# Fourteen weight rests of the first block, moved from GpSimd to VectorE

## The chip, the cores and the metric

The kernel runs on one core of a Trainium2 chip. The metric is the time of one execution on the device, in microseconds (us). Three runs of the kernel before the change gave 1178.1, 1179.83 and 1179.93 us (median 1179.83). TensorE (PE in the profile) multiplies, VectorE (DVE), ScalarE (ACT) and GpSimd (POOL) work element by element, and SyncE (SP) issues most of the loads.

## The reference, cut to what matters

```python
def first_block(x, c, ...):
    mod = jax.nn.silu(c) @ w_ada + b_ada
    shift1, scale1, gate1, shift2, scale2, gate2 = jnp.split(mod, 6, axis=-1)
    h = rms_norm(x, norm1_w) * (1.0 + scale1) + shift1
    proj = h @ w_in
    q, k, v, cb, cc, cx, iq, ik, iw = jnp.split(proj, offs, axis=-1)
    q = rms_norm(q by heads, q_norm_w); k = rms_norm(k by heads, k_norm_w)
    y_attn = dsa_attention(q, k, v, iq, ik, iw)
    ...
    x = x + gate1 * (y_mix @ w_out)
    x = x + gate2 * peer_ffn(rms_norm(x, norm2_w) * (1.0 + scale2) + shift2)

def dsa_attention(q, k, v, iq, ik, iw):      # L = 256, topk = 64
    rel = relu(einsum('bqhd,bsd->bqhs', iq, ik))
    score = einsum('bqhs,bqh->bqs', rel, iw) * idx_scale      # the "index sums"
    _, sel = top_k(where(causal, score, -inf), topk)          # the "choice of keys"
    return softmax(q . k[sel]) @ v[sel]
```

A second block of two layers follows, which the change does not touch.

## The kernel before, in words

There are 256 tokens (two tiles of 128) and a width of 1024. The first block's products are written out by hand, in one fixed order for each engine; semaphores join them, and every engine takes its own instructions in the order written.

**Weights in two parts.** A projection weight comes from memory in units of 256 columns (1 MB) into a ring of four places (`wring`). A unit is cut into two *pieces* of 128 columns. For each piece ScalarE writes a rounded copy (`whi`, function `split_hi`, profile line L633, "the cast"), and another engine writes what the rounding left out (`wlo`, `split_lo`, L640, "the rest"). TensorE multiplies three times per chunk (`by_parts`, L1288 to L1290) and asks for a piece's rest before its first product (`split_wait`). `whi` and `wlo` have four places, so the cast of piece n waits until TensorE is done with piece n - 4. SyncE's next load into a ring place waits for the rests of the unit that lay there.

The 32 pieces, in TensorE's order: 0 to 3 make q, 4 to 7 k, 8 to 11 v, 12 to 15 cc, 16 to 19 cx, 20 to 23 cb, 24 to 31 the output projection. Pieces 2 and 3 lie in a unit with a place of its own (`rows` in the trace); pieces 4 and 5 come with unit 5, the first unit loaded into a ring place after the index projections have left it.

The string `LO_1` says who makes each rest ("d" VectorE, "p" GpSimd). VectorE calls `low_to(n)`, which makes all rests up to piece n - 1; ScalarE calls `round_to(n)`, the same for the casts.

**TensorE's order around the change.** q0 (piece 0); the index products (L1391), whose six results ScalarE passes through a relu (L980); q1 to q3; k0 to k3; the sums of q's squares (L1404, `qk_sums(0)`); v (8 and 9 together, then 10 and 11); the sums of k's squares (`qk_sums(1)`); cc0 and cc1 (pieces 12, 13); a transposition of 1/|k| (L1413, waits for VectorE's reciprocals); cc2; its spread; cc3; the attention products. A result sits in one of two banks, and TensorE waits before it writes a bank that ScalarE still has to empty:

```python
            if j == 0 and b >= BATCH + 2:
                last = SEATS_1[first - 1][2]
                who = OWN_1[last - 1]
                pe.wait_ge({"a": taken_act, "d": taken_dve}[who], OWN_1[:last].count(who))
```

By the seats this means that q3 waits until ScalarE has taken q0 and q1 out (`take`, L968 and L969).

**VectorE's order.** Two rests; five *modulation tiles* (`ada_dots`, L1759: a row of `w_ada` times silu(c)), the index sums (L1838, L1841, L1844: for each of eight heads one instruction of 128x128 and one of 128x256), the choice of keys (eight rounds of L1849 and L1852, then L1855 and L1858), then a wait for the square roots of q's and k's norms (`qk_std`, from ScalarE's `qk_root`, L993, which follows `qk_sums(1)`), the reciprocals (L1865 to L1869), five more modulation tiles, the scaling of k (L1875), and from piece 16 on the rests again.

**The cast ahead of a load.** A cast of a unit's first piece waits for that unit's load:

```python
            if PIECES_1[n].column == 0:
                w_wait(act, PIECES_1[n].unit)
            before = [k for k, z in enumerate(PIECES_1) if z.place <= PIECES_1[n].place - PRING]
            if before:
                act.wait_ge(proj, DONE_1[before[-1]])
            nc.scalar.copy(parts(n)[0], piece_of_unit(n)).then_inc(w_hi, 1)
```

Of the kernel before, what the change touches and what calls it, by code (L numbers as in the profile page):

```python
# [26 lines left out]
KC = D // P  # L27
HEADS, DH = 8, 64
# [15 lines left out]
ADA_RING, FIRST_RING = 5, 8  # L44
# [64 lines left out]
def pieces(units):  # L109

    out, place = [], 0
    for n, (name, at, width, chunks) in enumerate(units, BATCH):
        for j in range(width // P):
            out.append(Piece(n, j * P, chunks, place))
            place += 1
    return out
# [20 lines left out]
WARM = (5, 2, 2)  # L137
ADA_AFTER = {4: range(16, 21), 7: (21, 22), 8: (23, 24), 9: (25, ), 13: range(26, 29), 18: range(29, 34), 22: (34, ), 20: (35, ), 25: (36, 37), 27: (38, 39)}
PIECES_1 = pieces(UNITS_1[BATCH:MIX_UNITS])
LO_1 = "d" * 2 + "p" * 14 + "d" * 16  # L140
HELD = 4
assert len(LO_1) == len(PIECES_1)
def ada_column(n):

    return n if n >= 2 * KC else n // 2 + (KC if n % 2 == 0 else 0)


def ada_place(n):

    if n < 2 * KC:  # L150
        return n % FIRST_RING, n // FIRST_RING, n - FIRST_RING if n >= FIRST_RING else None
    place, turn = (n - 2 * KC) % ADA_RING, (n - 2 * KC) // ADA_RING
    return place, 2 * KC // FIRST_RING + turn, n - (ADA_RING if turn else FIRST_RING)
# [124 lines left out]
def heads_of(t):  # L278

    return range(HEADS) if t == 0 else WIDE_HEADS  # L280


def banks_done(t, h):

    return h // 4 + 1 if t == 0 else 2 + WIDE_BANKS.index(h // 2) + 1


def head1(h):

    return 2 * (h % 4) + h // 4  # L290
# [22 lines left out]
def build(nc, a, out):  # L313
    ctx = ExitStack()
    with ctx:
# [3 lines left out]
        def sem(name):  # L319
            return ctx.enter_context(nc.semaphore(name))  # L320
# [152 lines left out]
        def full(ap):  # L473
            return ap.bitcast(F32)
# [22 lines left out]
        h_scaled = sem("h_scaled")  # L497
        proj = sem("proj")
        w_hi = sem("w_hi")
        w_lo = {"d": sem("w_lo_dve"), "p": sem("w_lo_pool")}  # L500

        h_split, mix_hi, mix_split = sem("h_split"), sem("mix_hi"), sem("mix_split")
        xh_ready, x_split = sem("xh_ready"), sem("x_split")
# [105 lines left out]
        def parts(n):  # L609

            piece = PIECES_1[n]
            return [z[:, piece.place % PRING, 0:piece.chunks * P].rearrange("p (k n) -> p k n", n=P) for z in (whi, wlo)]
# [8 lines left out]
        def piece_of_unit(n):  # L621
            piece = PIECES_1[n]
            return w_slot(piece.unit)[:, :, piece.column:piece.column + P]

        def split_hi(act, n):
# [9 lines that stand above are left out]
        def split_lo(eng, who, n):  # L635

            assert LO_1[n] == who
            eng.wait_ge(w_hi, n + 1)
            hi, lo = parts(n)
            eng.tensor_tensor(lo, piece_of_unit(n), full(hi), ALU.subtract).then_inc(w_lo[who], 1)  # L640

        def split_wait(eng, n):

            eng.wait_ge(w_lo[LO_1[n]], LO_1[:n + 1].count(LO_1[n]))

# [21 lines left out]
        def layer_part(kind, l, p):  # L667

            width = P if UNITS_2[p // 2][0] == "columns" else 512
            r = ring_place(l, p)  # L670
            if r is not None:
                z = {"hi": whi, "lo": wlo}[kind][:, r % PRING, :]
            elif p < FIRST_OWN + 2:
                q = p - FIRST_OWN
                z = {"hi": yh, "lo": yl}[kind][:, 4 * q:4 * q + 4, :].rearrange("p c t -> p (c t)")
            else:
                z = spare[kind][p - FIRST_OWN - 2]
            return z.rearrange("p (k n) -> p k n", n=width)

        def layer_raw(l, p):  # L680

            slot = wring[:, raw_turn(N1 + l * N2 + p // 2) % RING, :]
            if UNITS_2[p // 2][0] == "columns":
                return slot.rearrange("p (k n) -> p k n", n=2 * P)[:, :, p % 2 * P:(p % 2 + 1) * P]
            return slot.rearrange("p (k n) -> p k n", n=512)[:, 2 * (p % 2):2 * (p % 2) + 2, :]
# [16 lines left out]
        def layer_lo(dve, l, *pieces):  # L702

            for p in pieces:
                dve.wait_ge(w_hi, len(LO_1) + SPLIT_ORDER.index((l, p)) + 1)
                dve.tensor_tensor(layer_part("lo", l, p), layer_raw(l, p), full(layer_part("hi", l, p)), ALU.subtract).then_inc(w_lo["d"], 1)  # L706

        def wait_lo(eng, l, p):

            eng.wait_ge(w_lo["d"], LO_1.count("d") + SPLIT_ORDER.index((l, p)) + 1)  # L710

# [29 lines left out]
        def probs(buf, t, h):  # L741
            s = (t + 1) * P
            return buf[t][:, h * s:(h + 1) * s]
# [106 lines left out]
        def _(pool):  # L850
# [22 lines left out]
                pool.affine_select(out=keep[t], in_=keep[t], compare_op=ALU.is_ge, fill=LOW, base=t * P,  # L873
                                   pattern=[[-1, (t + 1) * P]], channel_multiplier=1).then_inc(const_ready, 1)

            for n in range(2, 16):
                split_lo(pool, "p", n)

            pool.wait_ge(par_loaded, 48)
            pool.affine_select(out=wsT[:, :, :], in_=wsT[:, :, :], compare_op=ALU.is_ge, fill=0.0, base=0,  # L880
                               pattern=[[0, LAYERS * 4], [1, P]], channel_multiplier=-1).then_inc(const_ready, 1)
# [6 lines left out]
            for g in range(NT * EXPERT_HEADS):  # L888
                pool.wait_ge(routed, g + 1)
                for j in range(PICKS):  # L890
                    n = g * PICKS + j
# [30 lines left out]
        def _(act):  # L922
# [15 lines left out]
            def round_to(n):  # L938

                for k in range(rounded[0], n):  # L940
                    split_hi(act, k)
                rounded[0] = n
# [19 lines left out]
            def take(dst, width=T, sq_to=None):  # L962

                m = taken[0]
                taken[0] += 1
                chunk_wait(act, m)
                if sq_to is not None:
                    nc.scalar.activation(sq_to, chunk_out(m, width), ACT.Square).then_inc(qk_sq, 1)  # L968
                nc.scalar.copy(dst, chunk_out(m, width)).then_inc(taken_act, 1)  # L969
# [2 lines left out]
                take(iqT[:, c, :])  # L972
            take(ikT)
            take(iw[:, :, :].rearrange("p n h -> p (n h)"), width=NT * HEADS)
            round_to(3)

            for n, b in enumerate((0, 1, *(2 + w for w in WIDE_BANKS))):
                act.wait_ge(idx_raw, n + 1)
                dst = relu[0][:, b * 512:(b + 1) * 512] if b < 2 else relu[1][:, (b - 2) * 512:(b - 1) * 512]
                nc.scalar.activation(dst, aux[:, b, :], ACT.Relu).then_inc(idx_relu, 1)  # L980
            round_to(4)
            for c in range(4):
                take(qn[:, c, :], sq_to=sq[:, c, :])
                if c % 2:
                    round_to(c + 5)
            for c in range(4):
                take(kn[:, c, :], sq_to=sq[:, 4 + c, :])
# [761 lines left out]
        def _(dve):  # L1749
# [3 lines left out]
            def ada_dots(lo, hi):  # L1753

                for n in range(lo, hi):
                    place, turn, _ = ada_place(n)
                    dve.wait_ge(ada_loaded[place], 16 * (turn + 1))
                    tile = ada[:, place, :]
                    v.tensor_tensor_reduce(tile, tile, cbc, 1.0, 0.0, ALU.mult, ALU.add,  # L1759
                                           mod[:, ada_column(n):ada_column(n) + 1]).then_inc(ada_used, 1)  # L1760
# [35 lines left out]
            lowered = [0]  # L1796

            def low_to(n):

                for k in range(lowered[0], n):  # L1800
                    split_lo(dve, "d", k)
                lowered[0] = n
# [22 lines left out]
            for c in range(KC):  # L1825
                h_low(c)
            low_to(2)
            ada_dots(2 * KC, 2 * KC + ADA_RING)

            dve.wait_ge(taken_act, 6)  # L1830
            dve.wait_ge(const_ready, 12)
            for n in range(HEADS):
                for t in range(NT):
                    h = heads_of(t)[n]
                    dve.wait_ge(idx_relu, banks_done(t, h))
                    w, r = iw[:, t, head1(h):head1(h) + 1], probs(relu, t, h)
                    if n == 0:
                        chain.mark(v.tensor_scalar(score[t], r, w, None, ALU.mult))  # L1838
                    else:
                        chain.wait(back=1)  # L1840
                        chain.mark(v.scalar_tensor_tensor(score[t], r, w, score[t], ALU.mult, ALU.add))  # L1841
            for t in range(NT):
                chain.wait(back=1)
                chain.mark(v.scalar_tensor_tensor(score[t], score[t], IDX_SCALE, keep[t], ALU.mult, ALU.add))  # L1844

            for n in range(TOPK // 8):
                for t in range(NT):
                    chain.wait(back=1)
                    chain.mark(v.max(top8[:, t, :], score[t] if n == 0 else left[t]))  # L1849
                for t in range(NT):  # L1850
                    chain.wait(back=1)
                    chain.mark(v.match_replace(left[t], top8[:, t, :], score[t] if n == 0 else left[t], LOW))  # L1852
            for t in range(NT):
                chain.wait(back=1)
                chain.mark(v.tensor_tensor(keep[t], score[t], left[t], ALU.is_gt))  # L1855
# [4 lines left out]
            def by_head(z):  # L1860

                return z.rearrange("p (t c s) -> p t s c", c=HC, s=2)

            dve.wait_ge(qk_std, 2)
            chain.mark(v.reciprocal(inv_q[:, :, :].rearrange("p t (s c) -> p t s c", s=2), by_head(qk_root_[:, 0, :])))  # L1865
            v.reciprocal(inv_k[:, :], qk_root_[:, 1, :]).then_inc(qk_inv, 1)
            chain.wait()
            chain.mark(v.tensor_scalar(inv_q[:, :, :], inv_q[:, :, :], ATT_SCALE, None, ALU.mult))
            chain.mark(v.tensor_tensor(qk_weight[:, :], cols[:, Q_W:Q_W + 1], cols[:, K_W:K_W + 1], ALU.mult))  # L1869
            ada_dots(2 * KC + ADA_RING, 2 * KC + 2 * ADA_RING)  # L1870
            dve.wait_ge(inv_k_spread, 1)
            chain.wait()
            for b in range(2):
# [9 lines left out]
                                                      ALU.add, ALU.max, smax[:, t, h:h + 1]))  # L1883
                chain.wait()

            lowered[0] = 16
            low_to(20)
            ada_dots(2 * KC + 2 * ADA_RING, 3 * KC + ADA_RING)
            ada_bias(2 * KC, 3 * KC)
# [484 lines left out]
```

## Time and profile before

| what | value |
|---|---|
| median of three runs | 1179.83 us |
| the profiled execution | 1179.42 us, span 1177.5 us |
| TensorE busy | 1049.6 us (89%) |
| VectorE busy | 847.9 us (72%) |
| ScalarE busy | 433.2 us (37%) |
| GpSimd busy | 304.5 us (26%) |
| DMA | 390.36 MB, mean 332 GB/s |

The profiled execution took 1.92 us more than its span, and 0.41 us less than the median. The stretch of the change is about 40 to 100 us of the span: ahead of it lies the load of the first weights, behind it the rest of the first attention, then from about 182 us the experts, and the two layers of the second block. Busy shares over the whole span say little about these 60 us; they are read below in their own rows.

### The profile page before, as it was taken

To read this page: it belongs to the slowest core of one execution; us is meant where nothing else is said; L and a number is where in the kernel's file an instruction comes from. 1 tells how busy PE (TensorE), PEld (TensorE's weight loads), DVE (VectorE), ACT (ScalarE), POOL (GpSimd) and SP (SyncE) were. 2 spreads that over 40 slices of the span, in tenths; PEclk is the share of its full clock that TensorE was granted. 3 is DMA by queue.
4 is the path that set the end of the run, shared out by engine and by line. 5 is a ranking of instruction groups with operands and counts; after the bars stand their busy time and mean duration, and the time that the engine had idled before them with its cause. 6 is when DMAs were issued, how large, how long until landed. Compare 5 with 4: busy or idle time off the path is not lost.

```text
span 1177.5 us, 18884 instructions
## 1 busy us (share of the span) xinstructions
PE 1049.6 (89%) x7587; PEld 979.1 (83%) x7587; DVE 847.9 (72%) x1787; ACT 433.2 (37%) x913; POOL 304.5 (26%) x303
## 2 busy tenths in 40 slices
PE   8999987999999977878777888878999999999997
PEld 6999986998899877878777778868899888898885
DVE  6998989677667667667776766655755868765776
ACT  3644842123212221222222122212557654476452
POOL 1471005343334333333333343434000000300000
PEclk9999999999999999999998998999999999999999
DMA  9965888999999999999999999999954655455540
GB/s 370 406 228 197 329 298 313 420 421 421 420 420 421 421 421 421 419 422 420 422 421 420 422 420 421 421 420 420 366 203 166 230 210 181 149 209 179 188 169 36
DMA packets 59481, 390.36 MB, mean 332 GB/s; under 512 B 6785, under 2 KB 7809, under 8 KB 15618
## 3 DMA queue, kind: packets, MB, share of 16 engines
q0 software_dynamic: 36864, 268.45, 55.0%
q1 hardware_dynamic: 21056, 120.10, 27.6%
q8 instruction: 60, 0.98, 0.3%
q10 hardware_dynamic: 1474, 0.60, 0.2%
q14 instruction: 27, 0.22, 0.0%
HBM read 388.08 MB, written 1.05 MB: 330 GB/s over the span
## 4 chain that ended last, share of the span: by engine, by line
PE 55%; DMA 29%; DVE 9%; ACT 4%; issue 2%; SPq 0%; DVEq 0%
DMA rows<-in_peer_uv,work 25%; PE aux L1568 20%; PE pj L1611 5%; PE pj L1613 5%; PE pj L1612 5%; PE pj L1288 4%; PE pj L1290 4%; PE pj L1289 4%; PE aux L1547 3%; DMA rows<-in_w_ada 2%; DVE rows L2053 2%; DMA low_pairs<-in_peer_uv,work 1%; DVE rows L1759 1%; ACT work L1144 1%; DVE low_pairs L1770 1%
## 5 line engine op out<-in xcount | busy, mean ns | idle before, releaser
L1568 PE MATMUL aux<-work,rows 128*128 128x128 f32 x2080 | 261.7, 290 | 76.3 <-ACT work L1144 76.3
L1568 PEld LDWEIGHTS aux<-work,rows 128*128 128x128 f32 x2080 | 254.7, 205 | 84.0 <-ACT work L1144 83.8
L1568 PE MATMUL aux<-work,low_pairs 128*128 128x128 f32 x2016 | 238.1, 279 | 28.4 <-ACT work L1144 28.2
L1568 PEld LDWEIGHTS aux<-work,low_pairs 128*128 128x128 f32 x2016 | 232.9, 195 | 32.1 <-ACT work L1144 32.0
L900 POOL DMA_INDIRECT rows<-in_peer_uv,work x130 | 125.6, 966 | 299.6 <-PE aux L1568 231.2
L706 DVE TENSOR_TENSOR wlo<-wring,whi 128x1024 fp32r<-128x1024 f32 x100 | 121.0, 1234 | 77.6 <-ACT whi L700 77.1
L900 POOL DMA_INDIRECT low_pairs<-in_peer_uv,work x126 | 118.5, 940 | 156.0 <-PE aux L1568 151.3
L1139 ACT ACTIVATE work<-work 128x4 f32<-128x4 f32 (+2 forms) x71 | 14.7, 207 | 360.2 <-DVE work L2053 360.2
L1288 PE MATMUL pj<-xh,whi 128*128 128x256 f32 x512 | 147.0, 287 | 0.2
L1290 PE MATMUL pj<-xh,wlo 128*128 128x256 f32 x512 | 145.5, 284 | 0.0
L1289 PE MATMUL pj<-xl,whi 128*128 128x256 f32 x512 | 145.5, 284 | 0.0
L2053 DVE CUSTOM_DVE_ANT_0 low_pairs<-low_pairs,aux 128x1024 f32<-128x1024 f32 x64 | 77.6, 1220 | 55.5 <-DMA low_pairs<-in_peer_uv,work 55.4
L700 ACT CAST whi<-wring 128x1024 fp32r<-128x1024 f32 x100 | 102.3, 1050 | 24.7 <-PE pj L1613 23.5
L2053 DVE CUSTOM_DVE_ANT_0 rows<-rows,aux 128x1024 f32<-128x1024 f32 x64 | 77.1, 1218 | 37.5 <-DMA rows<-in_peer_uv,work 37.2
L1288 PEld LDWEIGHTS pj<-xh,whi 128*128 128x128 f32 x512 | 98.9, 193 | 2.3 <-issue 1.8
L1289 PEld LDWEIGHTS pj<-xl,whi 128*128 128x128 f32 x512 | 99.0, 193 | 0.0
L1290 PEld LDWEIGHTS pj<-xh,wlo 128*128 128x128 f32 x512 | 98.9, 193 | 0.0
L2053 DVE CUSTOM_DVE_ANT_0 rows<-rows,pj 128x1024 f32<-128x1024 f32 x66 | 78.3, 1217 | 19.5 <-DMA rows<-in_peer_uv,work 19.2
L2053 DVE CUSTOM_DVE_ANT_0 low_pairs<-low_pairs,pj 128x1024 f32<-128x1024 f32 x62 | 73.9, 1218 | 24.5 <-DMA low_pairs<-in_peer_uv,work 24.3
L1144 ACT ACTIVATE work<-ident,work 128x128 f32<-128x128 f32 x256 | 82.6, 390 | 22.0 <-DVE work L2060 22.0
L1611 PE MATMUL pj<-whi,xh 128*128 128x512 f32 x192 | 75.9, 395 | 1.3 <-DVE xl L2067 1.3
L1612 PE MATMUL pj<-whi,xl 128*128 128x512 f32 x192 | 74.8, 390 | 0.0
(289 smaller groups left out, 1502.9 us busy)
## 6 DMA issues: line engine op xcount, KB each, us to landing
wring<-in_w SPq DMA_DIRECT2D x76, 1024.0 KB, 4.9
rows<-in_w_ada SPq DMA_DIRECT2D x40, 512.0 KB, 10.1
low_pairs<-in_w_ada SPq DMA_DIRECT2D x1, 4096.0 KB, 13.3
rows<-in_w SPq DMA_DIRECT2D x3, 1024.0 KB, 10.5
rows<-in_peer_uv,work POOLq DMA_INDIRECT x130, 17.4
work<-in_late_rows SPq DMA_DIRECT2D x2, 1024.0 KB, 7.6
xT<-in_gate_rows SPq DMA_DIRECT2D x2, 1024.0 KB, 7.3
rows<-in_norm_rows SPq DMA_DIRECT2D x2, 1024.0 KB, 7.5
```

Source lines behind the costliest of these rows:

```text
L700: nc.scalar.copy(layer_part("hi", l, p), layer_raw(l, p)).then_inc(w_hi, 1)
L706: dve.tensor_tensor(layer_part("lo", l, p), layer_raw(l, p), full(layer_part("hi", l, p)), ALU.subtract).then_inc(w_lo["d"], 1)
L900: pool.indirect_dma_start(out=pair(n), out_offset=None, in_=a["peer_uv"], in_offset=bass.IndirectOffsetOnAxis(ap=expert[g % EXPERTS][:, j: ...
L1144: nc.scalar.activation(diag[:, j, :], ident[:, :], ACT.Copy, scale=weight[g % 2][:, j:j + 1]).then_inc(diag_ready, 1)
L1288: mm(o, w[0], x[0], start=start, stop=False, skip_group_check=skip)
L1289: mm(o, w[0], x[1], start=False, stop=False, skip_group_check=skip)
L1290: return mm(o, w[1], x[0], start=False, stop=stop, skip_group_check=skip)
L1568: ins = mm(peer_sum[t][:, c * P:(c + 1) * P], pair(n)[:, D + c * P:D + (c + 1) * P], diag[:, n % PICKS, :], start=(n % (EXPERT_HEADS * PIC ...
L1611: mm(bank(u), hi[:, k, ts], w_hi_[:, j, :], start=(k == 0), stop=False)
L1612: mm(bank(u), lo[:, k, ts], w_hi_[:, j, :], start=False, stop=False)
L1613: ins = mm(bank(u), hi[:, k, ts], w_lo_[:, j, :], start=False, stop=(k == last))
L2053: v.tensor_tensor_reduce(row, row, h2_tok[g // EXPERT_HEADS], 1.0, 0.0, ALU.mult, ALU.add, dots[g % 2][:, j:j + 1]).then_inc(dotted, 1)
```

## The change

The fourteen rests that GpSimd made (pieces 2 to 15) are made by VectorE. They stand one at a time among its work: two among the first modulation tiles, two among the index sums, five among the rounds of the choice of keys (`LOWS_AMONG_PICKS`: after rounds 1, 3, 5, 6 and 7, counted from 0), one behind the choice, and two and two among the modulation tiles behind the reciprocals. ScalarE's casts of pieces 3 and 4 move ahead of the relus, and those of 5 to 7 come one at a time behind q1, q2 and q3.

```diff
-LO_1 = "d" * 2 + "p" * 14 + "d" * 16
+LO_1 = "d" * 32
+LOWS_AMONG_PICKS = (6, 7, 7, 8, 8, 9, 10, 11)
...
-        w_lo = {"d": sem("w_lo_dve"), "p": sem("w_lo_pool")}
+        w_lo = {"d": sem("w_lo_dve")}
...
-            for n in range(2, 16):
-                split_lo(pool, "p", n)
-
             pool.wait_ge(par_loaded, 48)
...
             take(iw[:, :, :].rearrange("p n h -> p (n h)"), width=NT * HEADS)
-            round_to(3)
+            round_to(5)
...
                 nc.scalar.activation(dst, aux[:, b, :], ACT.Relu).then_inc(idx_relu, 1)
-            round_to(4)
             for c in range(4):
                 take(qn[:, c, :], sq_to=sq[:, c, :])
-                if c % 2:
+                if c:
                     round_to(c + 5)
...
             low_to(2)
-            ada_dots(2 * KC, 2 * KC + ADA_RING)
+            for n in range(2):
+                ada_dots(2 * KC + n, 2 * KC + n + 1)
+                low_to(3 + n)
+            ada_dots(2 * KC + 2, 2 * KC + ADA_RING)
...
+                if n == 2:
+                    low_to(5)
+                if n == HEADS - 1:
+                    low_to(6)
...
                     chain.mark(v.match_replace(left[t], top8[:, t, :], score[t] if n == 0 else left[t], LOW))
+                low_to(LOWS_AMONG_PICKS[n])
...
+            low_to(12)
             dve.wait_ge(qk_std, 2)
...
             chain.mark(v.tensor_tensor(qk_weight[:, :], cols[:, Q_W:Q_W + 1], cols[:, K_W:K_W + 1], ALU.mult))
-            ada_dots(2 * KC + ADA_RING, 2 * KC + 2 * ADA_RING)
+            low_to(14)
+            ada_dots(2 * KC + ADA_RING, 2 * KC + ADA_RING + 2)
+            low_to(16)
+            ada_dots(2 * KC + ADA_RING + 2, 2 * KC + 2 * ADA_RING)
             dve.wait_ge(inv_k_spread, 1)
...
-            lowered[0] = 16
             low_to(20)
```

What the program's order shows, with each instruction's semaphores in brackets. Line numbers of the changed kernel differ by up to nine from those of the kernel before (L640 becomes L641, L980 becomes L978, L633 becomes L634).

ScalarE, from the emptying of the index projections (`take`) to q1; before:

```order
L969 COPY work<-aux 128x16 [waits proj]
L633 CAST whi<-rows 128x1024 [waits own_loaded0]
L980 ACTIVATE rows<-aux 128x512 [waits idx_raw] x6
L633 CAST whi<-rows 128x1024
L968 ACTIVATE low_pairs<-pj 128x256 [waits proj]
L969 COPY work<-pj 128x256
L968 ACTIVATE low_pairs<-pj 128x256 [waits proj]
L969 COPY work<-pj 128x256
L633 CAST whi<-wring 128x1024 [waits proj,w_loaded0]
```

and of the change:

```order
L967 COPY work<-aux 128x16 [waits proj]
L634 CAST whi<-rows 128x1024 [waits own_loaded0]
L634 CAST whi<-rows 128x1024
L634 CAST whi<-wring 128x1024 [waits proj,w_loaded0]
L978 ACTIVATE rows<-aux 128x512 [waits idx_raw] x6
L966 ACTIVATE low_pairs<-pj 128x256 [waits proj]
L967 COPY work<-pj 128x256
L966 ACTIVATE low_pairs<-pj 128x256 [waits proj]
L967 COPY work<-pj 128x256
```

The cast of piece 4, which waits for unit 5's load (`w_loaded0`), stood behind the six relus and behind the taking of q0 and q1 (two instructions each); it now stands ahead of all of them.

VectorE, from the end of the choice of keys on; before:

```order
L1858 TENSOR_SCALAR work<-work 128x128 [waits dve_chain]
L1858 TENSOR_SCALAR work<-work 128x256 [waits dve_chain]
L1865 RECIPROCAL inv_q<-qk_root_ 128x16 [waits qk_std]
L1866 RECIPROCAL inv_k<-qk_root_ 128x16
L1868 TENSOR_SCALAR inv_q<-inv_q 128x16 [waits dve_chain]
L1869 TENSOR_TENSOR qk_weight<-cols 128x1
L1759 ISA rows,mod<-rows 128x1024 [waits ada_loaded0]
```

and of the change:

```order
L1863 TENSOR_SCALAR work<-work 128x128 [waits dve_chain]
L1863 TENSOR_SCALAR work<-work 128x256 [waits dve_chain]
L641 TENSOR_TENSOR wlo<-wring,whi 128x1024 [waits w_hi]
L1871 RECIPROCAL inv_q<-qk_root_ 128x16 [waits qk_std]
L1872 RECIPROCAL inv_k<-qk_root_ 128x16
L1874 TENSOR_SCALAR inv_q<-inv_q 128x16 [waits dve_chain]
L1875 TENSOR_TENSOR qk_weight<-cols 128x1
L641 TENSOR_TENSOR wlo<-wring,whi 128x1024 [waits w_hi] x2
L1756 ISA rows,mod<-rows 128x1024 [waits ada_loaded0]
```

The rest of piece 11 stands ahead of the reciprocals, and the rests of 12 and 13 behind them; so these two now come after the wait for `qk_std`.

## Rows read from the trace of the kernel before

**Rows 1.** The page's first line: span of the profiled execution.

```profile
span 1177.5 us, 18884 instructions
```

**Rows 2.** Waits of PE, 30 to 240 us: total, times, longest.

```profile
PE aux L1413 <- DVE inv_k L1866: 2.4, 1, 2.4
```

**Rows 3.** Timeline of PE: start, duration, instruction, [idle before, releaser].

```profile
51.83 0.28 PE L1288 MATMUL pj<-xh,whi 128*128 128x256 f32 x1
...
66.23 1.84 PE L1404 MATMUL aux<-blk,low_pairs 128*128 128x2 f32 x16
67.94 0.36 PE L1288 MATMUL pj<-whi,xh 128*128 128x256 f32 x1
...
81.24 0.36 PE L1288 MATMUL pj<-xh,whi 128*128 128x256 f32 x1
...
89.65 0.28 PE L1413 MATMUL aux<-ident,inv_k 128*16 128x128 f32 x1 [2.42 <-DVE inv_k L1866]
...
99.31 2.89 PE L1427 MATMUL aux<-work 64*128 64x128 f32 x32
```

**Rows 4.** Windows: stretch, length, busy (count) by engine, granted PE clock, DMA.

```profile
87.00:90.00 3.00, 0.58 (x5) 0.38 (x5) 3.00 (x7) 0.68 (x3) 2.17 (x2) 1.00 0.09 36
90.00:94.00 4.00, 4.00 (x23) 4.00 (x23) 4.00 (x7) 2.11 (x3) 0.00 (x0) 0.57 0.53 157
94.00:97.00 3.00, 3.00 (x25) 2.74 (x25) 2.12 (x5) 0.00 (x0) 0.00 (x0) 1.00 0.93 284
```

**Rows 5.** Timeline of DVE, 48 to 90 us.

```profile
48.64 2.68 DVE L1838 TENSOR_SCALAR work<-rows,work 128x128 f32<-128x128 f32 x2
51.24 17.54 DVE L1841 SCALAR_TENSOR_TENSOR work<-rows,work 128x128 f32<-128x128 f32 x14
68.71 5.04 DVE L1844 SCALAR_TENSOR_TENSOR work<-work 128x128 f32<-128x128 f32 x2
73.67 0.61 DVE L1849 MAX8 top<-work 128x8 f32<-128x128 f32 x2
...
83.07 2.83 DVE L1855 TENSOR_TENSOR work<-work 128x128 f32<-128x128 f32 x2
85.82 3.50 DVE L1858 TENSOR_SCALAR work<-work 128x128 f32<-128x128 f32 x2
89.24 0.24 DVE L1865 RECIPROCAL inv_q<-qk_root_ 128x16 f32<-128x16 f32 x1
...
89.67 1.22 DVE L1759 CUSTOM_DVE_ANT_0 rows<-rows 128x1024 f32<-128x1024 f32 x1
```

**Rows 6.** Groups by line, 0 to 260 us: busy us, mean ns, idle before.

```profile
L640 POOL TENSOR_TENSOR wlo<-wring,whi 128x1024 fp32r<-128x1024 f32 x12 | 29.5, 2477 | 7.7 <-ACT whi L633 7.7
L640 DVE TENSOR_TENSOR wlo<-wring,whi 128x1024 fp32r<-128x1024 f32 x18 | 21.3, 1221 | 4.2 <-ACT whi L633 4.1
...
L1790 DVE SCALAR_TENSOR_TENSOR hT<-xT,gain,rstd 128x128 f32<-128x128 f32 x16 | 4.4, 346 | 0.1
...
L1912 DVE SCALAR_TENSOR_TENSOR low_pairs<-work,cols,low_pairs 128x256 f32<-128x256 f32 x8 | 3.2, 474 | 0.0
```

**Rows 7.** Timeline of SP, the issues of units 5, 6 and 7.

```profile
38.65 1.97 SPq L772 DMA_DIRECT2D wring<-in_w  x3
```

**Rows 8.** DMA issues, 38.6 to 39.2 us: count, KB each, us to landing.

```profile
wring<-in_w SPq DMA_DIRECT2D x1, 1024.0 KB, 10.5
```

**Rows 9.** Timeline of ACT, 40 to 83 us.

```profile
40.75 1.10 ACT L633 CAST whi<-rows 128x1024 fp32r<-128x1024 f32 x1
44.35 3.05 ACT L980 ACTIVATE rows<-aux 128x512 f32<-128x512 f32 x6 [2.50 <-PE aux L1391]
...
49.15 0.38 ACT L968 ACTIVATE low_pairs<-pj 128x256 f32<-128x256 f32 x1 [0.82 <-PE pj L1290]
...
50.21 2.03 ACT L633 CAST whi<-wring 128x1024 fp32r<-128x1024 f32 x2
...
82.11 0.28 ACT L993 ACTIVATE qk_root_<-aux,eps 128x16 f32<-128x16 f32 x1
```

**Rows 10.** Timeline of POOL: the experts' first gather.

```profile
182.47 1.88 POOL L900 DMA_INDIRECT rows<-in_peer_uv,work  x1 [64.83 <-DVE work L2040]
```

## The prediction

> **What bounds the kernel now.** I first read what TensorE waits for. From the first rested product at 40 us until 125 us it has one wait over half a microsecond: 2.42 us, for VectorE's reciprocals [rows 2, 3]. Everything else there is dense: from q3 at 51.83 to the sums of q's squares at 66.23 lie five pieces, 2.88 us each [rows 3]. So this stretch is bound by TensorE, plus one stop. [...]
>
> Next I read why VectorE is late at that stop. Its index sums run from 48.64 to 73.67, 25.0 us for nine pairs of instructions; its two closing pairs from 83.07 to 89.24, 6.2 us; the eight rounds of the choice between them take 9.40, 1.175 each [rows 5]. The same kinds take 0.27 us (128x128, 4.4 / 16) and 0.40 us (128x256, 3.2 / 8) where GpSimd makes no rests [rows 6], 0.67 a pair, so 6.0 and 1.3 us. GpSimd's rests thus cost VectorE about 24 us. The trace shows which instructions suffer: sums and compares do, the rounds do not.
>
> [...]
>
> **The change part by part.** Off GpSimd go fourteen rests, and with them about 24 us of VectorE's time. On VectorE come fourteen rests of 1.22 us (1.18 in a row [rows 6]), 16.5 us. On balance VectorE has some 7 us less to do. But the path is set by what stands ahead of what, in three places.
>
> *Piece 4's cast ahead of the relus.* It waits for unit 5, issued at 38.65 and landed 10.5 us later, at 49.15 [rows 7, 8]. Before, the cast stood behind q1's taking and ran at 50.21, so the wait was never seen [rows 9]. Now ScalarE stands from about 43 to 49.15, and queued behind are six relus and the taking of q0 and q1. Casts take 1.0 (2.03 for two), so the relus start at 50.2 instead of 44.35, and end 3.0 later at 53.2; q0 and q1 (1.1 us, 49.15 to 50.21 before) are out at 54.4 [rows 9]. Nothing in the change brings unit 5 sooner: its issue waits for TensorE, and the modulation tiles ahead of it are asked for as before.
>
> *q3.* TensorE may start q3 only when q1 is out: 54.4 instead of 51.83, a new stop of 2.6 us. That is as long as the old one, so I expect the lower clock again, 1.7 us. q3 to k3 and q's sums (4 x 2.88 + 2.88 + 1.71) then bring TensorE to v at 72.2; at full clock it would be 70.5.
>
> *VectorE up to the rest of piece 9*, which v needs. Tiles and rests 2, 3 are done by about 49.3, so it waits for relus. The third relu (0.5 us each) ends at 51.75, the first pair at 52.2. Two pairs, 1.34: 53.5. Rest 4: 54.7. Five pairs, 3.35: 58.1. Rest 5: 59.3. Scaling pair: 59.9. Seven rounds, 8.22, and rests 6 to 9, 4.72: 72.9. Rests 4 to 7 come about when TensorE asks for them (rest 7 at 67.0). So v starts at max(72.2, 72.9) = 72.9 instead of 67.94 [rows 3]: **+5.0**. The clock lost at q3 hides under VectorE; if VectorE were quicker it would not.
>
> *Rests 12 and 13 behind the square root.* v and k's sums take 13.30 as before: to 86.2. ScalarE takes v out and casts two pieces before its root, which began 0.87 behind the sums and took 0.28 [rows 3, 9]: 87.3. The reciprocal group takes 0.43 [rows 5], rest 12 another 1.22: TensorE starts piece 12 at 89.05, a stop of 2.86. Before, it ran 12 and 13 (5.76) and stopped at their end, arriving at the transposition 8.41 behind the sums; now 2.86 + 5.76 = 8.62: **+0.2**. So the old stop is not removed: VectorE is early at `qk_std`, but the rests that TensorE needs were put behind it. The clock falls as it did, 1.7 on both sides, no difference.
>
> *What costs nothing.* Rests 14 and 15 end at 94.8 (89.05 + 1.18 + two tiles, 2.3, + 2.36; a tile costs about as much as a rest), and piece 14 is wanted at 94.9 with its rest at 93.7; with that cover gone it is a tenth for a tenth. The last three tiles end near 98.3, ahead of the scaling of k, which waits for TensorE's spread after 100. Unit 9's load waits for rest 5 (59.3), lands some 10 us later [rows 8], and its casts stand behind v. GpSimd's earlier mask of 1 us falls among the rounds, which GpSimd does not slow [rows 5].
>
> From the attention products (99.31 before [rows 3]) on, order and waits are as they were, and the experts' gathers wait for VectorE's list, GpSimd idle 64.83 us before the first [rows 10]: I see nothing that absorbs a delay, so it is carried whole.
>
> Sum: 5.0 + 0.2 = 5.2 us. The profiled execution (1179.42; span 1177.5 [rows 1] and 1.92 around it) becomes 1184.6, the median 1185.0. I take 1184.8.
>
> **Bounds.** A pair of sums without GpSimd: at least 0.59 (half a round of four instructions on the same tiles [rows 5]), at most 0.82 (0.346 + 0.474, nothing overlapped [rows 6]). I take 0.67, since the pair alternates two tiles and each waits only for the instruction before the last. Over eight pairs that is -0.6 or +1.2; downward TensorE's 72.2 stops it at -0.7. Lower clock behind q3: from nothing (hidden anyway) to twice 1.7, which puts v at 73.9, +1.0. The closing pairs have no row without GpSimd; between 0.6 and 2.6 us each they end before the root comes, so they cost nothing. Ends: 1184.0 and 1187.
>
> **The rivals.**
> 1. *The clock stays up behind the new second stop.* For it: TensorE goes straight into dense products. Against: so it did before, and fell [rows 4]. 1.7 less: +3.5, 1183.1.
> 2. *Unit 5 is in place when the cast comes*, so relus stay at 44.35 and q3 does not stop. VectorE then starts its sums at 49.3 and reaches rest 9 after 6.0 + 2.4 + 8.2 + 4.7 at 70.6: v +2.7, root +0.2, together 1182.5. Against: 49.15 is a landing read off the trace.
> 3. *VectorE's chain is no bound and the clock stays up at both stops*: q3's 2.6 + 0.2 - 1.7 = +1.1, 1180.7, no change that can be told. It needs VectorE 2.4 us quicker than my rows.
> 4. *The time that GpSimd gives back decides* (the other side). Place: the stop before the transposition; price: the 4.1 us of stop and clock, so 1175.5. It decides if rest 9 is done by 67.94, 12 by 81.24 and 13 by 84.1, and q1 is out by 51.83. For it: 24 us given back against 16.5 added. Against: the cast ahead of the relus, and rest 12 behind a root that itself follows the sums at 81.24, which no free time of VectorE can change.
>
> **How the numbers follow.** Chances: forecast 0.70 (its own range 1183.6 to 1187.5), rivals 0.12, 0.07, 0.06, 0.05. A measurement of this kernel can tell about 0.2%, 2.4 us, from no change. Faster 0.05 (rival 4); the same 0.09 (rival 3 and part of 2); slower 0.86. The range 1182.3 to 1187.5 takes in rivals 1 and 2 and both ends of the bounds, and leaves out about 0.12.
>
> **What would show it.** In the profile after: ScalarE idle about 6 us before the cast of piece 4, with the load as releaser; relus from about 50; TensorE stopped about 2.6 us before q3 for ScalarE, and a granted clock near half behind it; index sums in some 8 us with two rests among them, no pair at 2.5; v near 73; TensorE stopped nearly 3 us before piece 12 for VectorE's rest, and no stop at the transposition; the attention products some 5 us later, and the first gather by as much. I am wrong if unit 5 lands well before 49, if the sums still drag without GpSimd, if v starts near 68 to 70, or if the delay at the attention products is not found again at the gathers.

## The result and the profile after

The changed kernel takes 1185.74 us (median of 5 runs, 1184.4 to 1186.95); the kernel before, run beside it, 1179.83 (median of 5, 1178.1 to 1181.61). The ratio is 1.0050, interval 1.0037 to 1.0064: slower by some 5.9 us. The profiled execution took 1184.40 us where that of before took 1179.42, 4.98 more; its span is 1182.5 [rows 1].

The waits of TensorE (PE) between 36 and 160 us: line and what it waited for, us in total, times, longest. One stop of 2.4 us [rows 2] has become two, of 2.5 and 2.8, and a short one of 0.43 (two waits of 0.7 and 0.3 us at 136 to 141 us are left out; every version has them behind the attention products):

```profile
PE pj L1285 <- DVE wlo L641: 3.2, 2, 2.8
PE pj L1285 <- ACT work L967: 2.5, 1, 2.5
```

TensorE's timeline (start, duration, instruction, idle before and what ended it), at q3, the sums of q's squares, v, the sums of k's squares, piece 12 and the attention products, which answers to [rows 3]:

```profile
54.36 0.55 PE L1285 MATMUL pj<-xh,whi 128*128 128x256 f32 x1 [2.54 <-ACT work L967]
...
70.11 1.84 PE L1401 MATMUL aux<-blk,low_pairs 128*128 128x2 f32 x16
72.38 0.36 PE L1285 MATMUL pj<-whi,xh 128*128 128x256 f32 x1 [0.43 <-DVE wlo L641]
...
83.96 1.84 PE L1401 MATMUL aux<-blk,low_pairs 128*128 128x2 f32 x16
88.56 0.58 PE L1285 MATMUL pj<-xh,whi 128*128 128x256 f32 x1 [2.75 <-DVE wlo L641]
...
103.77 2.89 PE L1424 MATMUL aux<-work 64*128 64x128 f32 x32
```

q3 starts 2.53 us later than before, v 4.44 later, and the attention products 4.46 later. ScalarE's timeline (answering to [rows 9]) has the cause of the first stop: 6.55 us idle until a load lands, the cast of piece 4, and only then the six relus.

```profile
49.14 1.05 ACT L634 CAST whi<-wring 128x1024 fp32r<-128x1024 f32 x1 [6.55 <-DMA wring<-in_w]
50.09 3.03 ACT L978 ACTIVATE rows<-aux 128x512 f32<-128x512 f32 x6
...
86.54 0.28 ACT L990 ACTIVATE qk_root_<-aux,eps 128x16 f32<-128x16 f32 x1
```

VectorE's timeline (answering to [rows 5]): the index sums with a rest among them, then rest 9 (71.07) among the rounds of the choice, a long wait for the root, and rests 12 and 13 behind it.

```profile
50.81 0.29 DVE L1838 TENSOR_SCALAR work<-rows,work 128x128 f32<-128x128 f32 x1 [2.19 <-ACT rows L978]
...
53.27 1.22 DVE L641 TENSOR_TENSOR wlo<-wring,whi 128x1024 fp32r<-128x1024 f32 x1
54.41 3.38 DVE L1841 SCALAR_TENSOR_TENSOR work<-rows,work 128x128 f32<-128x128 f32 x10
...
71.07 1.21 DVE L641 TENSOR_TENSOR wlo<-wring,whi 128x1024 fp32r<-128x1024 f32 x1
...
86.85 0.25 DVE L1871 RECIPROCAL inv_q<-qk_root_ 128x16 f32<-128x16 f32 x1 [10.24 <-ACT qk_root_ L990]
...
87.29 2.35 DVE L641 TENSOR_TENSOR wlo<-wring,whi 128x1024 fp32r<-128x1024 f32 x2
```

Five pairs of sums take 3.38 us, 0.68 each, where GpSimd's rests had stretched them to 2.5 [rows 5]. The 24 us do come back to VectorE: its nine pairs of sums take 6.05 us and its two closing pairs 0.96, where both together took 31.2 [rows 5], and it stands idle for 10.24 us at the root. Nothing waits for it sooner, so they buy nothing. The windows of TensorE (stretch, length, busy and count, granted clock, DMA share, GB/s) show the clock fall behind the second stop, as behind the old one [rows 4]; behind q3's stop it fell to 0.50, too (54 to 56 us).

```profile
86.00:88.00 2.00, 0.00 (x0) 1.00 0.00 0
88.00:90.00 2.00, 1.44 (x6) 0.50 0.00 0
90.00:92.00 2.00, 2.00 (x13) 0.65 0.67 164
92.00:94.00 2.00, 2.00 (x19) 1.00 0.98 397
```

GpSimd's timeline: the delay at the products is found again, to the hundredth, at the experts' first gather (+4.46 against [rows 10]).

```profile
186.93 1.88 POOL L898 DMA_INDIRECT rows<-in_peer_uv,work  x1 [64.83 <-DVE work L2048]
```

### The profile page after: what moved, and what is told of

Same layout as the page of the kernel before. It is cut to its first block, busy times and chain, and to the rows that moved or that the text cites. A ratio compares the mean times of both kernels' runs of the same rounds, so it can differ in the third digit from the quotient of the medians.

```text
span 1182.5 us, 18884 instructions
## 1 busy us (share of the span) xinstructions
PE 1046.9 (89%) x7587; PEld 976.2 (83%) x7587; DVE 837.4 (71%) x1801; ACT 433.0 (37%) x913; POOL 270.5 (23%) x289
## 4 chain that ended last, share of the span: by engine, by line
PE 57%; DMA 29%; DVE 8%; ACT 4%; issue 2%; SPq 0%; DVEq 0%; ACTq 0%
DMA rows<-in_peer_uv,work 25%; PE aux L1565 20%; PE pj L1608 5%; PE pj L1609 5%; PE pj L1610 5%; PE pj L1285 5%; PE pj L1287 4%; PE pj L1286 4%; PE aux L1544 3%; DVE rows L2061 2%; DMA low_pairs<-in_peer_uv,work 1%; DMA rows<-in_w_ada 1%; DMA wring<-in_w 1%; ACT work L1141 1%; PE aux L1359 1%
## 5 line engine op out<-in xcount | busy, mean ns | idle before, releaser
L1565 PE MATMUL aux<-work,rows 128*128 128x128 f32 x2080 | 256.9, 287 | 76.2 <-ACT work L1141 76.2
L1565 PEld LDWEIGHTS aux<-work,rows 128*128 128x128 f32 x2080 | 249.8, 201 | 83.8 <-ACT work L1141 83.7
L2061 DVE CUSTOM_DVE_ANT_0 low_pairs<-low_pairs,aux 128x1024 f32<-128x1024 f32 x64 | 77.6, 1220 | 54.4 <-DMA low_pairs<-in_peer_uv,work 53.5
L1610 PE MATMUL pj<-wlo,xh 128*128 128x512 f32 x192 | 74.8, 390 | 0.0
```

The costliest lines, as they stand in the source:

```text
L1565: ins = mm(peer_sum[t][:, c * P:(c + 1) * P], pair(n)[:, D + c * P:D + (c + 1) * P], diag[:, n % PICKS, :], start=(n % (EXPERT_HEADS * PIC ...
L1610: ins = mm(bank(u), hi[:, k, ts], w_lo_[:, j, :], start=False, stop=(k == last))
L2061: v.tensor_tensor_reduce(row, row, h2_tok[g // EXPERT_HEADS], 1.0, 0.0, ALU.mult, ALU.add, dots[g % 2][:, j:j + 1]).then_inc(dotted, 1)
```

## The experiments

My theory: the time is lost by order, that is by the cast of piece 4 ahead of the relus, rest 9 too late for v, and rests 12 and 13 behind the wait for the root. The rival: the amount of work on VectorE, or a slower stretch elsewhere. Each ratio is to the kernel before, timed beside it, and a time "under the changed kernel" compares what each is above its own kernel before (5.91 us for the changed kernel); "the gather" is the experts' first gather, 182.47 before and 186.93 after the change.

**One: the cast at its old place.**

```diff
-            round_to(5)
+            round_to(4)
             for n, b in enumerate((0, 1, *(2 + w for w in WIDE_BANKS))):
                 ...
+            round_to(5)
             for c in range(4):
```

> The changed kernel with one line moved: ScalarE casts piece 4 behind the six relus (as before the change) and ahead of the taking of q0 and q1; VectorE's order stays. Theory (order costs, not amount): relus from about 44.2, index sums from 48.7 without waiting, q3 without a stop, piece 9's rest and v at 69.7 instead of 72.4; the stop of 2.75 us before piece 12 stays. So 2.7 us less than the changed kernel: about 1183.0 against 1185.7. Rival (VectorE simply has fourteen rests more to do, wherever they stand): no difference, 1185.7, v still near 72.

Measured: 1184.24 us (1183.2 to 1186.03), ratio 1.0036 (1.0024 to 1.0049), 1.4 us under the changed kernel, with intervals that overlap. In its trace q3 does not stop, and v starts 3.00 us earlier (2.7 expected), but with a longer stop of its own, and a lower clock behind it that the changed kernel did not have there. TensorE's timeline at v and its windows:

```profile
69.38 0.55 PE L1286 MATMUL pj<-whi,xh 128*128 128x256 f32 x1 [1.03 <-DVE wlo L641]
...
68.00:70.00 2.00, 0.97 (x7) 0.83 0.02 8
70.00:72.00 2.00, 2.00 (x11) 0.50 0.92 254
72.00:74.00 2.00, 2.00 (x16) 0.82 0.64 270
```

From v to the sums of k's squares it is 13.04 us (69.38 to 82.42), where the changed kernel, at a clock of 1.00, takes 11.58 (72.38 to 83.96). So of the 3.00 us 1.46 are lost again, and piece 12 starts 1.54 earlier. The gather is only 0.10 earlier. TensorE's windows behind the same stop of 2.75 us show why: the clock stays low for about twice as long as in the changed kernel.

```profile
86.00:88.00 2.00, 0.98 (x4) 0.59 0.00 0
88.00:90.00 2.00, 2.00 (x12) 0.50 0.51 86
90.00:92.00 2.00, 2.00 (x11) 0.50 0.94 397
92.00:94.00 2.00, 2.00 (x14) 0.70 0.95 336
```

From piece 12 to the attention products it is 16.65 us here (87.02 to 103.67), 15.21 in the changed kernel (88.56 to 103.77), and 13.94 in experiment two (87.08 to 101.02), where the clock stays at 1.00. So the lower clock costs 2.7 us here and 1.3 in the changed kernel: another 1.44 us lost, which leaves the 0.10. The cast's share is shown at v, where it is worth 3.00 us. In this execution the clock took nearly all of it back; what of the 1.4 us between the medians is the cast's is not shown.

**Two: rests 12 and 13 ahead of the wait for the root.**

```diff
-            low_to(12)
+            low_to(14)
             dve.wait_ge(qk_std, 2)
             ...
-            low_to(14)
```

> The changed kernel with the rests of pieces 12 and 13 ahead of VectorE's wait for the square roots instead of behind it. Theory: VectorE idles there for 10 us anyway, both rests are done by 85.1, TensorE goes from k's sums straight into piece 12, no stop before the transposition, and the granted clock stays at 1.00: 2.75 + 1.4 = 4.1 us less than the changed kernel, about 1181.6; v still at 72.4. Rival (fourteen rests too many for VectorE): the two rests only push the reciprocals, a stop of about 2.4 us comes back at the transposition, 1185.7.

Measured: 1182.11 us (1180.78 to 1184.73), ratio 1.0021 (1.0011 to 1.0031), 3.5 us under the changed kernel (4.1 expected). Piece 12 starts at 87.08 without a stop, and the gather is at 184.20, 2.73 earlier. TensorE's timeline has stops at q3, of 2.33 us, and at v, of 1.02 (and one of 0.34 at 66.45), then the sums of k's squares and the attention products:

```profile
54.22 0.36 PE L1285 MATMUL pj<-xh,whi 128*128 128x256 f32 x1 [2.33 <-ACT work L967]
...
72.29 0.36 PE L1285 MATMUL pj<-whi,xh 128*128 128x256 f32 x1 [1.02 <-DVE wlo L641]
...
85.37 1.84 PE L1401 MATMUL aux<-blk,low_pairs 128*128 128x2 f32 x16
...
101.02 2.89 PE L1424 MATMUL aux<-work 64*128 64x128 f32 x32
```

TensorE's windows have a second result: the clock does not fall behind the longer of the two, but behind the shorter.

```profile
54.00:56.00 2.00, 1.78 (x15) 1.00 1.05 396
...
72.00:74.00 2.00, 1.71 (x13) 0.93 0.49 74
74.00:76.00 2.00, 2.00 (x12) 0.50 0.95 393
76.00:78.00 2.00, 2.00 (x14) 0.72 0.61 127
```

v starts at 72.29, as in the changed kernel (72.38), though TensorE lost no clock on the way. So rest 9 on VectorE sets v's start, and the clock lost at q3 was hidden under it, as predicted. The clock lost behind v is not hidden: from v to the sums of k's squares it is 13.08 us here and 11.58 in the changed kernel. Without these 1.50 us the gather would be 4.2 earlier and not 2.73, by an estimate from these rows; the expectation had 4.1.

**Three: both mends**, that is the edits of one and two together.

> Both edits together. Theory: the two terms add, 6.8 us less than the changed kernel, about 1178.9, that is 0.9 under the kernel before: v 1.8 us later than before, and the old stop with its clock loss (4.1 us at most) gone. Rival: as the changed kernel, 1185.7; or the terms overlap and only the larger one counts, 1181.6.

Measured: 1179.6 us (1178.06 to 1182.89), ratio 1.0002 (0.9991 to 1.0014): the loss is gone, with all fourteen rests still on VectorE. The one wait left between 36 and 130 us is at v, for the rest of piece 9; the clock behind it is 0.53 and 0.62 from 70 to 74 us, which the expectation (0.9 us under the kernel before) did not have, and the gather is at 181.19.

```profile
PE pj L1286 <- DVE wlo L641: 1.0, 1, 1.0
```

**Four: the kernel before, with rests 14 and 15 alone moved** from GpSimd to VectorE, behind the reciprocals. These two were GpSimd's part in the stretch of VectorE's two closing pairs.

```diff
-LO_1 = "d" * 2 + "p" * 14 + "d" * 16
+LO_1 = "d" * 2 + "p" * 12 + "d" * 18
...
+            lowered[0] = 14
+            low_to(16)
             ada_dots(2 * KC + ADA_RING, 2 * KC + 2 * ADA_RING)
```

> The kernel before, with only the rests of pieces 14 and 15 moved from GpSimd to VectorE, right behind the reciprocals; casts and all else as before. Theory (the old stop came from VectorE's closing pairs held up by GpSimd's last rests): GpSimd ends at 83.3, the closing pairs take 1.2 us instead of 6.2, the reciprocals are done by about 85, the transposition at 87.0 has no stop and the clock stays up: 2.4 + 1.7 = 4.1 us less than before, 1175.7. Rival (rests on VectorE cost TensorE time wherever they stand): the stop moves to piece 14, whose rest ends at 86 to 87, and the time stays at 1179.8 or rises.

Measured: 1177.39 us (1174.86 to 1180.8), ratio 0.9979 (0.9969 to 0.9988). VectorE's timeline: the reciprocals start at 84.86 instead of 89.24, so TensorE does not stop at the transposition (87.23), the clock stays at 1.00, and the gather is 3.96 earlier than before.

```profile
68.64 2.82 DVE L1844 SCALAR_TENSOR_TENSOR work<-work 128x128 f32<-128x128 f32 x2
...
80.75 2.96 DVE L1855 TENSOR_TENSOR work<-work 128x128 f32<-128x128 f32 x2
83.63 1.31 DVE L1858 TENSOR_SCALAR work<-work 128x128 f32<-128x128 f32 x2
84.86 0.24 DVE L1865 RECIPROCAL inv_q<-qk_root_ 128x16 f32<-128x16 f32 x1
...
85.29 2.36 DVE L640 TENSOR_TENSOR wlo<-wring,whi 128x1024 fp32r<-128x1024 f32 x2
```

The expectation was missed in two places. The closing pairs take 4.1 us (80.75 to 84.86) and not 1.2, and the time falls by 2.3 us and not 4.1. GpSimd's timeline shows what still ran beside these pairs, rests 12 and 13, and its mask of 1.28 us follows at 83.38:

```profile
78.62 4.81 POOL L640 TENSOR_TENSOR wlo<-wring,whi 128x1024 fp32r<-128x1024 f32 x2 [4.90 <-ACT whi L633]
```

And of the 4.38 us by which the reciprocals are earlier, 2.32 were there when the closing pairs began (80.75 instead of 83.07): the scaling pair ahead of the rounds took 2.82 us instead of 5.04 [rows 5], and up to there the edit changes nothing. So the stop is gone, but what share of the 4.38 us the two moved rests have is not shown, and the kernel before has one profile only, which can't say how its scaling pair varies.

**Five: the changed kernel's second stop filled with work**, by matmuls whose results nobody uses.

```diff
             qk_sums(1)
+            pe.wait_ge(idx_relu, 6)
+            for _ in range(22):
+                mm(aux[:, 5, 0:T], ident[:, :], xT[:, 0, :], start=True, stop=True)
             whole(h_in, 2)
```

> The changed kernel with 22 matmuls of 256 columns (results not used) put on TensorE between the sums of k and piece 12, so that its 2.75 us stop there is filled with work and its length is kept. If the lower clock behind that stop comes from the idle time, the clock stays at 1.00 from 88 to 92 us, the attention products come about 1.5 us earlier than at 103.77 us, and the time is about 1184.3 us where the changed kernel has 1185.7. If the clock falls for another reason, or if the time lost to it is hidden behind VectorE, the products stay at 103.8 and the time at 1185.7. Extra work that reaches past the end of rest 12 (88.5 us) would cost up to 0.3 us.

Measured: 1192.3 us (1190.39 to 1193.2), ratio 1.0097 (1.0081 to 1.0112). I had the size of the filling wrong: each of these products runs as two halves (44 instructions in the trace for the 22 written), 0.22 us apart at a clock of 1.00, and they held TensorE from 87.30 to 97.0, far past rest 12, as the group of their line says:

```profile
L1409 PE MATMUL aux<-xT,ident 128*128 128x256 f32 x44 | 9.7, 381 | 0.0
```

What it still shows is that from 84 to 104 us the clock is 1.00 throughout.

**Six: the kernel before with the casts' new order alone.** GpSimd keeps its rests. Besides the casts of pieces 3 and 4 only that of piece 6 comes earlier.

> The kernel before with ScalarE's new order of casts alone: the cast of piece 4 ahead of the relus, those of pieces 6 to 8 one place earlier; GpSimd keeps its fourteen rests. By the theory that this cast waits for unit 5's landing and stops TensorE ahead of q's last chunk: a stop of about 2.5 us at 52 us, relus that end about 2.5 us later, the index sums of VectorE too, and the root and piece 12 with them; k's sums end 2.5 us later than at 79.7, or 4 us if the clock falls behind the stop: 1182.3 to 1183.7 us. By the rival that the later casts give time back, or that GpSimd's slow rests bound the stretch anyway: 1179.7 within 0.8.

Measured: 1181.55 us (1178.69 to 1183.08), ratio 1.0011 (1.0000 to 1.0022). Neither number was met. q3 stops for 2.33 us as expected, yet the gather comes 1.09 earlier than before. The timeline of VectorE shows what I had not thought of:

```profile
53.32 11.14 DVE L1840 SCALAR_TENSOR_TENSOR work<-rows,work 128x128 f32<-128x128 f32 x14
64.38 0.61 DVE L1843 SCALAR_TENSOR_TENSOR work<-work 128x128 f32<-128x128 f32 x2
...
76.38 0.41 DVE L1857 TENSOR_SCALAR work<-work 128x128 f32<-128x128 f32 x2
84.97 0.25 DVE L1864 RECIPROCAL inv_q<-qk_root_ 128x16 f32<-128x16 f32 x1 [8.18 <-ACT qk_root_ L992]
```

With other times for the casts, GpSimd's rests fall otherwise: it pauses 2.15 us before the three that it makes from 55.19 to 62.6, as its timeline says,

```profile
55.19 7.40 POOL L640 TENSOR_TENSOR wlo<-wring,whi 128x1024 fp32r<-128x1024 f32 x3 [2.15 <-ACT whi L633]
```

so that three rests fall beside the fourteen sums, where in the kernel before six did (51.37 to 67.84). The sums take 11.14 us instead of 17.54 [rows 5], and the closing compares, now over before GpSimd's last four rests begin at 81.01, 2.14 and 0.41 instead of 2.83 and 3.50. VectorE is in time for the root, and the stop at the transposition goes (0.4 us are left at the attention products). So the cast's stop is real, and so is a gain against it, which the changed kernel has no use for. The profiled execution (1179.34) is among the lowest of the twelve, of which nine lie between 1180.6 and 1183.1; whether those lost clock behind q3, no trace of mine says.

**Seven: both mends, and the rests of pieces 8 and 9 one round earlier.**

```diff
-LOWS_AMONG_PICKS = (6, 7, 7, 8, 8, 9, 10, 11)
+LOWS_AMONG_PICKS = (6, 7, 7, 8, 9, 10, 10, 11)
```

> The changed kernel with both mends (cast of piece 4 at its old place, rests 12 and 13 ahead of the root's wait) and the rests of pieces 8 and 9 one round of MAX8 and MATCH_REPLACE earlier, about 65 and 67 us. By the theory that only what stands ahead of what costs time: no stop of TensorE ahead of v (1.0 us in the version with both mends), no lower clock behind it (about 1.7 us), attention products at 95.3 us instead of 98.0, time 1176.9 us, with all fourteen rests on VectorE. By the rival that the rests' 17 us on VectorE are themselves on the path: the rounds end later, the root and the masks with them, and the time stays at 1179.6 within 0.8.

Measured: 1177.25 us (1176.03 to 1179.16), ratio 0.9972 (0.9963 to 0.9982). Of the one short wait for a rest that is left, the waits of TensorE say:

```profile
PE pj L1286 <- DVE wlo L641: 0.2, 1, 0.2
```

The clock is 1.00 in every window from 48 to 108 us, and TensorE's timeline has the attention products 8.22 earlier than in the changed kernel:

```profile
95.55 2.89 PE L1425 MATMUL aux<-work 64*128 64x128 f32 x32
```

This and experiment four are faster than both kernels, and can't be told from each other. VectorE does all fourteen rests here, so the amount that it has to do costs no time that these runs can tell.

**Eight: five's filling, shorter and of another kind** (the edit against five).

```diff
-            for _ in range(22):
-                mm(aux[:, 5, 0:T], ident[:, :], xT[:, 0, :], start=True, stop=True)
+            for _ in range(20):
+                mm(aux[:, 5, 0:T], xh[:, 0, 0:P], xh[:, 0, :], start=True, stop=True)
```

> The changed kernel with 20 matmuls of 256 columns on h's halves (results not used; of the kind that takes 0.12 us each at full clock, where the 44 halves of the first filling took 9.7 us) between the sums of k and piece 12: 2.4 us of work in a stop of 2.75 us. By the theory that the lower clock behind this stop follows from the idle time: clock 1.00 from 88 to 92, attention products 1.5 us earlier than the changed kernel's 103.77, time 1184.3 us (1183.9 to 1184.8). By the rival that the loss comes without the idle time too, or is hidden: products at 103.8, time 1185.7 within 0.6.

Measured: 1184.53 us (1183.48 to 1186.53), ratio 1.0046 (1.0030 to 1.0062), 0.8 us under the changed kernel; in the profiled execution the gather is at 185.70, 1.23 earlier. The 0.12 us that the expectation has for one product is what the traces show: the 20 products stand as 20 instructions in TensorE's timeline, the first from 85.68 and the last from 88.0, 0.12 us apart, as those of piece 12 are behind them (from 88.80, 88.92 and 89.04).

```profile
85.68 2.63 PE L1409 MATMUL aux<-xh 128*128 128x256 f32 x20
```

Of the stop ahead of piece 12 0.26 us are left. The windows of TensorE stay at 1.00, also from 88 us on:

```profile
88.00:90.00 2.00, 1.74 (x15) 1.00 0.00 0
90.00:92.00 2.00, 2.00 (x19) 1.00 0.69 201
```

The reciprocals (86.86) come when they did, so the wait for rest 12 stays: the 1.23 us are the clock's share of that stop. By the times alone it can't be told from the changed kernel (1.0046 and 1.0050, intervals that overlap) nor from the rival; the windows and the gather of this one execution decide it.

## Why the prediction was right

The time came out 0.9 us above the forecast of 1184.8, inside its own range, and by the steps that were named. That the profile's 4.98 us lie so near to the sum of 5.2 is partly luck: its terms up to the attention products came to 4.46, and the rest of the program added 0.5.

- **Piece 4's cast.** Unit 5 landed at 49.14 (49.15 read off), ScalarE stood 6.55 us, the relus began at 50.09 (50.2). That the cast makes the stop is shown by its going in experiment one and by its coming in six, with the casts' order alone.
- **q3.** A stop of 2.54 (2.6), and the clock at 0.50 behind it. Its price was put at 1.7, an estimate from the old stop (0.57 in the 4 us behind it [rows 4], 4 x 0.43), and measured 1.3: from q3 to the sums of q's squares it is 15.75 us (54.36 to 70.11), and 14.46 in experiment six (54.32 to 68.78), where the clock stayed up. That this loss is hidden under VectorE is shown by experiment two, where it did not occur and v started at the same time.
- **v waits for rest 9: the term of +5.0 measured +4.4.** Rest 9 ended at 72.28 and not 72.9, by small pieces along the whole chain: the first two pairs ended at 53.36 for 53.5, the scaling pair at 59.47 for 59.9, and the rest of the 0.6 us was in the rounds and rests, each starting up to 0.1 us before the one ahead of it has ended (rest 9 ends at 72.28, the MAX8 behind it starts at 72.20). The order of the two bounds was as worked out: v waited 0.43 for VectorE.
- **Rests 12 and 13 behind the root: the term of +0.2 measured -0.1.** From the end of k's sums (88.56 - 2.75 = 85.81) to the attention products it is 17.96 us, and was 18.07 before [rows 3]; the 0.1 left to 4.46 lies in v and the sums. The stop was 2.75 (2.86). The clock was lost on both sides, within the pieces now and behind the transposition before, but not 1.7 on each: 1.3 now (worked out at experiment one), and 1.6 before (9.66 us from the transposition to the attention products [rows 3], 8.10 in experiment four). Experiment two gives what the order costs against its mend, 3.5 us; eight says that 1.2 of the stop's price is clock.
- **The rest of the program is rigid**: the delay at the products, 4.46, is that of the gather. From there to the end it is 995.6 us (995.0 before); in the profiled executions of all versions 995.0 to 996.5, so that 4.98 at the end, and not 4.46, lies within what this part varies by.
- **The medians differ by 5.9**, 0.9 more than the profiles: the changed kernel's profiled execution is the fastest of its five, 1.34 under their median, and that of before is 0.41 under its own. In all versions the time against that of before is 0.2 to 2.3 us worse than the gather's. The profiled execution of before, whose 995.0 from the gather on is the shortest of all, may have lost more at its stop than its usual run; that is argued, not shown.

Of the rivals, the first (clock up) did not happen in this execution, but would have changed little at q3 and 1.2 at piece 12. The second fell with the landing at 49.14. The third fell with v's wait for rest 9 and the low clock behind both stops. The fourth did not happen in the changed kernel, but its prize of 4.1 us (the stop of 2.4 and the 1.7 of lower clock behind it) is there: in experiments four and seven the gather comes 3.96 and 3.76 earlier than before. In time it is 2.3 and 3.1 us, 1177.4 and 1177.3 (I had 1175.5), and both need another order than the change's. For the first only two of the fourteen rests had to leave GpSimd.

## What to carry to other kernels

Before work is moved from a slow engine to one with room, ask at each place where it is put what that engine waits for there: an instruction that TensorE needs, queued behind a wait that it does not need, costs its lateness whatever is free elsewhere. Here rests 12 and 13 behind the wait for the root cost 3.5 us (experiment two), while VectorE stood idle for 10.24. The same holds for the conversion ahead of it, as for a cast that was moved ahead of six relus onto a load that had not landed (ScalarE idle for 6.55 us, and v 3.00 us later than in experiment one). Then look for the smallest part of the move that takes the known stop away: with two rests moved the old stop was gone here (experiment four), where fourteen, put behind the wrong waits, brought two new ones.

## What the runs showed of the hardware

The granted clock does not fall alike behind like stops. After 2.54 us of idle before q3 it fell to 0.50 in the changed kernel (54 to 57 us); after 2.33, 1.90, 2.33 and 2.40 us at the same place it stayed at 1.00 (experiments two, five, six and eight). After 1.0 us before v it fell to 0.50 in experiments one, two, three and five and stayed at 1.00 in eight. After the same 2.75 us before piece 12 it was low for about 3 us in the changed kernel and for about 6 in experiment one. So where nothing hid them, the stops of 1.0 to 2.8 us cost their length, and the lower clock behind them between nothing (at v in experiment eight) and 2.7 us more (at piece 12 in experiment one). A pair of index sums took 0.68 us in the changed kernel, without GpSimd's rests, and 2.5 in the kernel before, beside them; a round of the choice took 1.17 us in the first, and 1.175 in the second, where GpSimd made its last four rests from 78.46 on, beside the last rounds. That this price depends on how the two engines' times happen to fall, experiments six and four showed: 17.54 us or 11.14 for the same fourteen sums with six or three of GpSimd's rests beside them, and 5.04 or 2.82 for the same scaling pair.
